# Both MLPs of a three-layer model by one level of Strassen's scheme

## The chip, the cores and the metric

The kernel runs on one core of a Trainium2 chip. The metric is the device time in microseconds of one execution of the whole program. It is written by hand in Bass: each engine (TensorE, VectorE, ScalarE, GpSimd, and SyncE, which only issues DMAs) has a program of its own, in a fixed order, and the engines wait for each other on semaphores. All data are fp32. Before the change the kernel takes 3924.77 us (median of three runs, 3924.21 to 3929.39).

## The reference

The model has 512 tokens of width 1,024. An RWKV-7 layer and an attention layer with forget gates each end with an MLP; a third layer (a delta rule, a latent attention and a mixture of experts) follows. Only the first two MLPs are changed:

```python
def sq_relu_mlp(h, w_up, w_down):
    return jnp.square(jax.nn.relu(h @ w_up)) @ w_down

h = modulate(rms_norm(x, norm_mlp_g[i]), sh2, sc2)
x = x + (1.0 + gt2) * sq_relu_mlp(h, mlp_up[i], mlp_down[i])
```

`w_up` is 1,024 x 4,096 and `w_down` 4,096 x 1,024.

## The kernel before

Activations lie transposed: `x3` (the residual stream, in X) and `h3` (the normed input, in H) are 8 tiles of 128 features x 512 tokens, and `hid` is 32 such tiles in the large SBUF array A. There are eight PSUM banks `BK` of 128 x 512.

`pe_mlp` has two halves. In the up half, output tile j takes 8 matmuls of 512 columns (`pe_proj`, line 505) into bank j % 4. ScalarE applies ReLU from the bank into `hid` (`ac_mlp`, line 1215), GpSimd squares the tile in place (`gp_mlp`). In the down half, eight output tiles in four pairs take 32 matmuls each. VectorE adds each to the residual with the gate `g1` in one instruction (`dv_mlp`, line 1227).

The weights come in pieces of 1 MB through a ring of five slots (`Ring`, line 186; `load`, line 272). `sp_mlp` issues them on SyncE in a fixed order; a load waits there until the reader of what its slot held before (TensorE, or VectorE for keys that begin with "md") has finished, and all later loads wait behind it.

Beside the MLP, generators are woven in turns (`woven`, line 96): the MLP's and those of the modulation vectors of the next layers (`sp_mod`, `dv_mod`, `pe_mod`). The latter multiply a vector by a 1,024 x 6,144 matrix in 12 groups of 512 columns (and by a 1,024 x 2,048 matrix in four more in the first MLP). VectorE does a group in two halves of four instructions of 512 columns; TensorE sums the rows with four matmuls of one column, for which it waits until VectorE has done the second half. VectorE takes a turn for each half group and a third without work; so do SyncE and TensorE.

Before an MLP lies a norm: ScalarE squares the eight residual tiles, GpSimd adds the squares (`gp_squares`), TensorE sums over partitions (`pe_squares`), ScalarE forms `rstd` (LN and EXP, after a table load), VectorE multiplies (`dv_norm`), ScalarE scales and shifts (`ac_normed`). After the second MLP two norms follow one another and are computed together (`ac_gates`, `gp_gates`, `pe_gates`, `dv_gates`; `V2_` is the second one's variance).

## Time and profile before

| | |
|---|---|
| Median of three runs | 3924.77 us |
| The profiled execution | 3922.38 us |
| Its span, first to last instruction | 3920.6 us |
| TensorE busy | 3655.2 us, 93% of the span |
| VectorE, ScalarE, GpSimd busy | 1054.0, 726.9, 334.9 us |
| Mean granted TensorE clock | 0.965 of full |
| First MLP, second MLP (TensorE's pieces of the chain) | 455.73 us, 453.38 us |
| DMA over the span | 452.68 MB, mean 115 GB/s |

The profile is one execution on the chip. Busy times of engines overlap. The chain that ended last is followed back from the last instruction to whatever released each step; time on it is time that sets the end. In a row of instructions, `out<-in` names the tiles (A, H, X, W, SM are SBUF arrays, `con` the constants, `bank` PSUM); L79, L70, L73, L76 and L87 are the helpers for matmul, TENSOR_TENSOR, TENSOR_SCALAR, SCALAR_TENSOR_TENSOR and activation. PEld is TensorE's weight load, which overlaps the matmuls. An fp32 matmul appears as two records. [...]

### The profile page before, as it was taken

The numbers are of one execution on the slowest core, as the hardware profiler recorded it, in microseconds if no ns is written. First come the engines' busy times: TensorE is split into PE (matmuls) and PEld (weight loads), VectorE is DVE, ScalarE is ACT, GpSimd is POOL, SyncE is SP. The second block draws the span as 40 slices with busy tenths as digits, with TensorE's granted clock in tenths as the row PEclk, the third lists the DMA queues.
The fourth block names the chain that finished last, engine by engine and source line by source line (L and its number), as shares of the span: only waits on it lengthen the run. The fifth ranks groups of instructions, "written<-read, shape, count | busy, mean of one in ns | idle before, by whom it ended". The sixth has DMA issues, their size and how long they took to land.

```text
span 3920.6 us, 50342 instructions
## 1 busy us (share of the span) xinstructions
PE 3655.2 (93%) x22738; PEld 1866.3 (48%) x22738; DVE 1054.0 (27%) x1939; ACT 726.9 (19%) x1419; POOL 334.9 (9%) x278
## 2 busy tenths in 40 slices
PE   6699998899999999999998999998898999899998
PEld 2255656444444446544444455557443444443443
DVE  4533334223212004232101344444112210200111
ACT  1132333200002114210001223223102220200001
POOL 0211110011001000011003101000000001200000
PEclk8899999899999999999998999999799999999999
DMA  8310001254433120144421111100010112399997
GB/s 293 91 34 24 25 12 35 86 172 167 144 119 106 55 76 22 40 154 161 160 77 51 48 34 33 34 23 13 32 57 27 39 33 99 128 407 409 409 409 284
DMA packets 285143, 452.68 MB, mean 115 GB/s; under 512 B 16576, under 2 KB 190912, under 8 KB 284544
## 3 DMA queue, kind: packets, MB, share of 16 engines
q1 hardware_dynamic: 284928, 449.45, 32.6%
q8 instruction: 179, 2.93, 0.3%
q14 instruction: 36, 0.29, 0.0%
HBM read 445.19 MB, written 4.19 MB: 115 GB/s over the span
## 4 chain that ended last, share of the span: by engine, by line
PE 87%; ACT 5%; DVE 3%; DMA 2%; issue 1%; SPq 0%; POOL 0%; POOLq 0%; DVEq 0%; ACTq 0%
PE bank L79 87%; ACT A L87 2%; DMA A<-in_w_up 1%; ACT SM L87 1%; DVE A L70 1%; DVE A L76 0%; DMA W<-in_w_up 0%; ACT L90 0%; ACT H L87 0%; ACT A L86 0%; SPq L93 0%; DVE X L76 0%; ACT X L87 0%; POOL SM L70 0%; DMA A<-in_x 0%
## 5 line engine op out<-in xcount | busy, mean ns | idle before, releaser
L79 PE MATMUL bank<-A,W 128*128 128x512 f32 (+3 forms) x2336 | 1063.3, 606 | 36.8 <-DMA W<-in_rw_g 18.4
L79 PE MATMUL bank<-H,W 128*128 128x512 f32 x2288 | 1041.5, 605 | 46.3 <-ACT SM L87 23.5
L79 PE MATMUL bank<-A 64*64 64x64 f32 (+6 forms) x12000 | 718.1, 248 | 48.6 <-ACT A L87 37.9
L79 PEld LDWEIGHTS bank<-A 64*64 64x64 f32 (+3 forms) x12000 | 549.7, 145 | 339.7 <-issue 152.0
L79 PEld LDWEIGHTS bank<-A,W 128*128 128x128 f32 (+3 forms) x2336 | 421.5, 189 | 567.4 <-issue 505.4
L79 PEld LDWEIGHTS bank<-H,W 128*128 128x128 f32 x2288 | 426.0, 192 | 556.0 <-issue 518.5
L87 ACT ACTIVATE A<-bank 128x512 f32<-128x512 f32 (+4 forms) x571 | 267.4, 472 | 1443.1 <-PE bank L79 1434.3
L79 PE MATMUL bank<-A,H 128*64 128x512 f32 (+1 forms) x1096 | 281.0, 595 | 11.8 <-ACT H L87 8.1
L76 DVE SCALAR_TENSOR_TENSOR SM<-W,cact,SM 128x512 f32<-128x512 f32 x245 | 201.1, 821 | 155.1 <-DMA W<-in_w_mod 62.7
L79 PE MATMUL bank<-W,H 128*64 128x512 f32 (+3 forms) x952 | 214.3, 488 | 21.2 <-ACT mods L87 12.5
L76 DVE SCALAR_TENSOR_TENSOR X<-bank,mods,X 128x512 f32<-128x512 f32 x104 | 77.8, 750 | 530.9 <-PE bank L79 528.5
L70 POOL TENSOR_TENSOR A<-A 128x512 f32<-128x512 f32 x94 | 104.3, 1109 | 1208.6 <-ACT A L87 505.6
L79 PEld LDWEIGHTS bank<-A,H 128*64 128x64 f32 (+1 forms) x1096 | 89.9, 140 | 176.3 <-issue 149.5
L87 ACT ACTIVATE SM<-X 128x512 f32<-128x512 f32 x56 | 35.0, 629 | 669.5 <-DVE X L76 656.8
L70 POOL TENSOR_TENSOR SM<-SM 128x512 f32<-128x512 f32 x42 | 55.3, 1316 | 1109.7 <-ACT SM L87 1108.9
L79 PEld LDWEIGHTS bank<-W,H 128*64 128x64 f32 (+1 forms) x952 | 90.2, 176 | 122.5 <-issue 98.4
L70 DVE TENSOR_TENSOR A<-bank,A 128x512 f32<-128x512 f32 (+2 forms) x67 | 45.2, 675 | 362.4 <-PE bank L79 359.2
L70 DVE TENSOR_TENSOR A<-bank,SM 128x512 f32<-128x512 f32 (+1 forms) x17 | 11.0, 686 | 403.2 <-PE bank L79 398.0
L87 ACT ACTIVATE A<-A 128x512 f32<-128x512 f32 (+1 forms) x161 | 92.7, 603 | 116.3 <-DVE A L73 78.7
L79 PE MATMUL bank<-A,con 128*128 128x512 f32 (+2 forms) x158 | 87.4, 642 | 16.4 <-ACT A L87 14.2
L87 ACT ACTIVATE H<-bank 128x512 f32<-128x512 f32 x56 | 31.8, 600 | 371.9 <-PE bank L79 348.5
L73 DVE TENSOR_SCALAR SM<-W,cact 128x512 f32<-128x512 f32 x35 | 21.0, 600 | 236.5 <-DMA W<-in_mod_w 110.8
(151 smaller groups left out, 1974.9 us busy)
## 6 DMA issues: line engine op xcount, KB each, us to landing
W<-in_mod_w SPq DMA_DIRECT2D x48, 1024.0 KB, 7.5
A<-in_w_gate SPq DMA_DIRECT2D x47, 1024.0 KB, 18.5
A<-in_w_up SPq DMA_DIRECT2D x42, 1024.0 KB, 18.5
A<-in_w_down SPq DMA_DIRECT2D x40, 1024.0 KB, 18.7
W<-in_mlp_up SPq DMA_DIRECT2D x32, 1024.0 KB, 5.8
W<-in_mlp_down SPq DMA_DIRECT2D x32, 1024.0 KB, 5.0
W<-in_w_mod SPq DMA_DIRECT2D x24, 1024.0 KB, 7.6
W<-in_w_down SPq DMA_DIRECT2D x24, 1024.0 KB, 18.4
```

Of the source, the lines that this page charges most:

```text
L70: return self.e.tensor_tensor(o, x, y, op)
L73: return self.e.tensor_scalar(o, x, s1, s2, op0, op1) if op1 is not None else self.e.tensor_scalar(o, x, s1, None, op0)
L76: return self.e.scalar_tensor_tensor(out=o, in0=x, scalar=s, in1=y, op0=op0, op1=op1, **kw)
L79: return self.e.matmul(o, l, r, start=start, stop=stop, skip_group_check=True)
L87: return self.e.activation(o, i, func, bias=bias, scale=scale)
```

## The change

Each product is cut into 2 x 2 blocks: of the weights by rows and columns, of the activations by features and tokens (`lo` and `hi` are tokens 0 to 255 and 256 to 511). Seven block products replace the eight of the plain scheme; each is the product of a sum of weight blocks and a sum of input blocks.

TensorE goes through 32 steps per MLP (`pe_seven`). In a step, each of seven products takes 4 matmuls of 128 x 128 weights by 256 columns into a bank of its own, in the order 1, 2, 6, 7, 5, 3, 4. In the up half a step finishes tiles j and j + 16 of `hid`; in the down half four steps accumulate, and finish tiles n and n + 4 of `x3`.

VectorE forms the weight sums S1 to S4 one step ahead (`dv_sums`, four instructions of 512 columns; the first of an MLP ahead of its norm), the input sums of the up half once (four of 1,024 columns), most of those of the down half (`dv_turns`, three of 1,024 columns, four times), and puts the products together (`dv_unite`: seven instructions of 256 columns for an up step, eleven for a down group). ScalarE copies product 1 from PSUM into UA and applies ReLU in place. GpSimd squares as before and forms the input sum hT2 (two of 1,024 columns, four times). A weight load is 1 MB as before, in two DMAs for an up step and four for a down step.

Around it: the squares of the norms after the MLPs are taken in the order in which tiles get done, at the end of the second MLP GpSimd instead of ScalarE makes all but one of the squares scaled by `final_g`, the constants array is five blocks of 128 columns shorter (dropped or merged), and two small sums use a broadcast column in place of a constant.

```diff
+        SEVEN = (1, 2, 6, 7, 5, 3, 4)
+        BANK = {1: 0, 2: 1, 3: 2, 4: 3, 5: 4, 6: 5, 7: 7}
...
+                for j in range(16):
+                    load(sp, ("mw", l, j), *[(1024 * n, (0, P), (8, 128), rows128(up[:, 2048 * n + 128 * j:2048 * n + 128 * j + 128])) for n in range(2)])
+                    yield
+                    yield
...
+        def pe_seven(pe, l, i, g, rhs, first, last, ready):
+
+            k, there = ring["mw", l, i]
+            pe.wait_ge(ring.sems[k], there)
+            for p in SEVEN:
+                if first and g:
+                    pe.wait_ge(*((s_ac, nac["r1", l, g - 1]) if p == 1 else (s_dv, ndv["ev", l, g - 1, p])))
+                if p in (3, 5, 6, 7):
+                    pe.wait_ge(s_dv, ndv["S", l, i])
+                    w = q4(SW[i % 2][{5: 0, 6: 1, 7: 2, 3: 3}[p]])
+                else:
+                    w = q4(quarter(l, i, {1: 0, 2: 1, 4: 3}[p]))
+                for kk in range(4):
+                    ready(p, kk)
+                    m = pe.mm(BK[BANK[p]][:, lo], w[:, kk, :], rhs[p][:, kk, :], first and kk == 0, last and kk == 3)
+                if p == 4:
+                    npe.mark_next("free", "mw", l, i)
+                m.then_inc(s_pe, npe("pr", l, i, p))
+                if p == 7:
+                    yield
...
+                rhs = {1: h3[:, 0:4, lo], 2: h3[:, 4:8, lo], 3: h3[:, 4:8, hi], 4: xT[3], 5: xT[0], 6: xT[1], 7: xT[2]}
+                for j in range(16):
+                    yield from pe_seven(pe, l, j, j, rhs, True, True, of_h)
+                    yield
...
+            for g in range(20):
+                if 1 <= g <= 16:
+                    relu(g - 1)
+                if g:
+                    ac.wait_ge(s_dv, ndv["ua", l, g - 1])
+                ac.wait_ge(s_pe, npe["pr", l, g if g < 16 else 16 + 4 * (g - 16) + 3, 1])
+                ac.act(UA, BK[BANK[1]][:, lo], COPY).then_inc(s_ac, nac("r1", l, g))
...
+        def dv_sums(dv, l, i):
+
+            k, there = ring["mw", l, i]
+            dv.wait_ge(ring.sems[k], there)
+            a11, a12, a21, a22 = [quarter(l, i, q) for q in range(4)]
+            S1, S2, S3, S4 = SW[i % 2]
+            if i >= 2:
+                dv.wait_ge(s_pe, npe["pr", l, i - 2, 3])
+            dv.tt(S1, a21, a22, ADD).then_inc(s_dv, ndv())
+            n1 = ndv.n
+            dv.tt(S3, a11, a21, SUB).then_inc(s_dv, ndv())
+            dv.wait_ge(s_dv, n1)
+            dv.tt(S2, S1, a11, SUB).then_inc(s_dv, ndv())
+            dv.wait_ge(s_dv, ndv.n)
+            dv.tt(S4, a12, S2, SUB).then_inc(s_dv, ndv("S", l, i))
...
+            dv.wait_ge(s_pe, npe["pr", l, i, 2])
+            quarter_of(2, UA, j, lo)
+            dv.wait_ge(s_dv, ndv.n)
+            dv.wait_ge(s_pe, npe["pr", l, i, 6])
+            dv.tt(UA, R(6), UA, ADD).then_inc(s_dv, ndv("ev", l, g, 6))
+            dv.wait_ge(s_dv, ndv.n)
+            dv.wait_ge(s_pe, npe["pr", l, i, 7])
+            dv.tt(VA, R(7), UA, ADD).then_inc(s_dv, ndv("ev", l, g, 7))
+            dv.wait_ge(s_dv, ndv.n)
+            dv.wait_ge(s_pe, npe["pr", l, i, 5])
+            dv.tt(UA, R(5), UA, ADD).then_inc(s_dv, ndv())
+            quarter_of(5, VA, j + far, hi)
...
+            quarter_of(3, UA, j, hi, done(j))
...
+            quarter_of(4, VA, j + far, lo, done(j + far))
...
+            dv.tt(hT3[:, K1, :], hid[:, K2, hi], hid[:, K1, hi], SUB).then_inc(s_dv, ndv("hT", l, c, 7))
+            dv.tt(hT1[:, K1, :], hid[:, K1, hi], hid[:, K1, lo], SUB).then_inc(s_dv, ndv("hT", l, c, 5))
+            dv.wait_ge(s_dv, ndv.n)
+            dv.tt(hid[:, K1, hi], hid[:, K2, lo], hT2[:, K1, :], SUB).then_inc(s_dv, ndv("hT", l, c, 4))
...
+                for i in range(32):
+                    if i == 16:
+                        dv_turns(dv, l, 0)
+                    if i < 31:
+                        dv_sums(dv, l, i + 1)
+                    if 16 <= i < 19:
+                        dv_turns(dv, l, i - 15)
+                    yield
+                    if i < 16:
+                        dv_unite(dv, l, i)
+                    elif i % 4 == 3:
+                        dv_unite(dv, l, 16 + (i - 16) // 4, g1)
+                    yield
...
+                gp.tt(SQA, SQA, sq, ADD).then_inc(s_gp, ngp())
+                gp.wait_ge(s_gp, ngp.n)
+                gp.ts(sq, sq, gain(n), gain(n), MUL, MUL).then_inc(s_gp, ngp())
+                gp.wait_ge(s_gp, ngp.n)
+                gp.tt(SQG, SQG, sq, ADD).then_inc(s_gp, ngp("sum", "final1", n) if n < 6 else ngp("sumg"))
```

## Rows read from the trace of the kernel before

**Rows 1.** The page: TensorE's busy time, and the chain that ended last by engine.
```profile
PE 3655.2 (93%) x22738; PEld 1866.3 (48%) x22738; DVE 1054.0 (27%) x1939; ACT 726.9 (19%) x1419; POOL 334.9 (9%) x278
...
PE 87%; ACT 5%; DVE 3%; DMA 2%; issue 1%; SPq 0%; POOL 0%; POOLq 0%; DVEq 0%; ACTq 0%
```
**Rows 2.** The chain in order of time, both MLPs: start, length, what, records (weight loads counted).
```profile
771.66 455.73 PE bank L79 x1144
...
1668.68 453.38 PE bank L79 x1120
```
**Rows 3.** Busy time by window, second MLP: length, each engine's busy time, clock, DMA share.
```profile
1669.00:1895.00 226.00, 226.00 (x580) 104.79 (x580) 71.92 (x94) 22.98 (x38) 34.15 (x31) 0.99 0.49 163
```
**Rows 4.** Groups of instructions by form, second MLP: count, busy, mean ns, idle before.
```profile
L79 PE MATMUL bank<-H,W 128*128 128x512 f32 x512 | 225.4, 600 | 3.2 <-ACT H L87 3.2
...
L76 DVE SCALAR_TENSOR_TENSOR SM<-W,cact,SM 128x512 f32<-128x512 f32 x84 | 68.1, 811 | 65.8 <-DMA W<-in_w_mod 62.7
L70 POOL TENSOR_TENSOR A<-A 128x512 f32<-128x512 f32 x38 | 43.2, 1137 | 207.9 <-ACT A L87 207.9
...
L79 PE MATMUL bank<-con,SM 128*128 128x1 f32 x96 | 11.4, 240 | 0.0
```
**Rows 5.** Timeline of TensorE in the second MLP, at its start and near its end.
```profile
1671.38 0.34 PEld L79 LDWEIGHTS bank<-H,W 128*128 128x128 f32 x1 [0.52 <-ACT H L87]
1672.23 0.34 PEld L79 LDWEIGHTS bank<-H,W 128*128 128x128 f32 x1 [0.52 <-issue]
...
2089.70 32.35 PE L79 MATMUL bank<-A,W 128*128 128x512 f32 x75
```
**Rows 6.** Timeline of weight loads, attention (384 and 256 columns) and experts (128 columns).
```profile
1528.90 0.51 PEld L79 LDWEIGHTS bank<-con 128*128 128x128 f32 x2
...
1531.01 0.41 PEld L79 LDWEIGHTS bank<-con 128*128 128x128 f32 x2
...
3419.89 4.21 PEld L79 LDWEIGHTS bank<-A 128*128 128x128 f32 x37
```
**Rows 7.** Groups of VectorE instructions by form, whole span.
```profile
L70 DVE TENSOR_TENSOR A<-bank,A 128x512 f32<-128x512 f32 x56 | 38.6, 690 | 259.0 <-PE bank L79 258.4
...
L76 DVE SCALAR_TENSOR_TENSOR A<-bank,A 128x128 f32<-128x128 f32 x56 | 19.5, 348 | 43.0 <-PE bank L79 43.0
...
L70 DVE TENSOR_TENSOR A<-A,bank 128x128 f32<-128x128 f32 x56 | 15.7, 280 | 11.5 <-PE bank L79 11.4
...
L76 DVE SCALAR_TENSOR_TENSOR H<-X,mods,SM 128x512 f32<-128x512 f32 x8 | 8.3, 1103 | 0.0
```
**Rows 8.** Timeline of the end of the second MLP.
```profile
2116.77 1.27 POOL L70 TENSOR_TENSOR SM<-SM 128x512 f32<-128x512 f32 x1 [45.58 <-ACT SM L87]
...
2122.09 0.75 DVE L76 SCALAR_TENSOR_TENSOR X<-bank,mods,X 128x512 f32<-128x512 f32 x1 [6.12 <-PE bank L79]
...
2126.87 0.69 DVE L76 SCALAR_TENSOR_TENSOR A<-bank,SM 128x512 f32<-128x512 f32 x1 [3.42 <-ACT SM L87]
...
2132.37 1.88 POOL L73 TENSOR_SCALAR X<-X,cols 128x512 f32<-128x512 f32 x1
```
**Rows 9.** DMA issues: source, count, KB each, median us from issue to landing.
```profile
W<-in_w_mod SPq DMA_DIRECT2D x24, 1024.0 KB, 7.6
...
W<-in_w_in SPq DMA_DIRECT2D x32, 512.0 KB, 5.2
...
con<-in_const SPq DMA_DIRECT2D x1, 1152.0 KB, 5.4
```
**Rows 10.** Timelines of VectorE and GpSimd where both work, second MLP.
```profile
1678.52 2.98 DVE L76 SCALAR_TENSOR_TENSOR SM<-W,cact,SM 128x512 f32<-128x512 f32 x3
...
1679.44 1.51 POOL L70 TENSOR_TENSOR A<-A 128x512 f32<-128x512 f32 x1 [20.66 <-ACT A L87]
```
**Rows 11.** Timeline of the gap ahead of the second MLP.
```profile
1662.83 0.75 DVE L76 SCALAR_TENSOR_TENSOR X<-bank,mods,X 128x512 f32<-128x512 f32 x1 [6.12 <-PE bank L79]
...
1667.00 4.90 DVE L70 TENSOR_TENSOR H<-X,SM 128x512 f32<-128x512 f32 x8 [3.01 <-ACT SM L87]
1667.72 5.75 ACT L87 ACTIVATE H<-H,mods 128x512 f32<-128x512 f32 x8 [0.76 <-DVE H L70]
```

## What I expect and why

> **What bounds the kernel now.** I read the page first. TensorE is busy for 93% of the span and carries 87% of the chain that ended last [rows 1], so the question for any stage is whether TensorE has a gap in it. The chain in order of time then shows both MLPs as one unbroken piece of TensorE work each: 455.73 us in the first, 453.38 us in the second [rows 2]. The busy time by window agrees: in 226 us of the second MLP TensorE is busy for 226 us at a granted clock of 0.99, VectorE for 71.9, ScalarE for 23.0, GpSimd for 34.2 [rows 3]. So the MLPs are TensorE time and nothing else, and the other engines have room.
>
> The records explain that time. Each fp32 matmul leaves two records. One MLP has 512 matmuls of 512 columns, 1,024 records (512 have the weights beside H, as many beside A), and 96 records of one column for the modulation rows [rows 4]. 75 records take 32.35 us, 0.429 us each after taking off the last one's tail [rows 5]. 1,024 x 0.429 = 439.3; the 96 small ones 11.4 [rows 4]; together 450.7. [...]
>
> **Part 1: fewer, shorter matmuls (removes time from TensorE).** Seven products of four matmuls in each of 32 steps are 896 matmuls of 256 columns, 1,792 records, against 1,024 of 512 columns. The price of a 256-column record is the key number. The MLP has none, but the attention stage has some: a weight load starts when the matmul ahead of it starts, so a pair of loads lasts one matmul and the last load (0.19): 0.41 - 0.19 = 0.22 for 256 columns, 0.51 - 0.19 = 0.32 for 384 [rows 6]. 37 loads with 128-column matmuls take 4.21 us, (4.21 - 0.19) / 36 = 0.112 each [rows 6], with a full 128x128 weight load behind every one. So the weight load hides under 0.112 us already, and at 256 columns the columns decide. Half of 0.429 is 0.2145; the row rounds to 0.22. [...] 1,792 x 0.216 = 387.1, so 52.2 less per MLP, **104.4 less in both**; bounds 384.4 (109.8 less) and 394.2 (90.2 less).
>
> **Part 2: the work VectorE gains, and whether it keeps up.** VectorE prices: 512 columns 0.690 and 128 columns 0.280 for TENSOR_TENSOR [rows 7], so 1.07 ns a column and 0.143 fixed: 256 columns 0.417, 1,024 columns 1.24. With a gate (SCALAR_TENSOR_TENSOR) 0.348 and 0.750 [rows 7, 8], so 0.48 for 256. A step must wait for its own result about 0.05 between dependent instructions.
> - Weight sums: 4 x 0.690 + 0.1 = 2.9 us a step.
> - Uniting the products of an up step: 7 x 0.417 + 6 x 0.05 = 3.2 us. Of a down group, every fourth step: 3 x 0.417 + 8 x 0.48 + 0.4 = 5.5 us.
> - Turns of the hidden tiles: 3 x 1.24 = 3.7 us, four times. Input sums: 4 x 1.24 = 5.0 us, once.
> - The modulation, as before: a half group is 0.5 + 3 x 0.81 + 0.1 = 3.0 us [rows 4], in two of three turns of the weaving.
>
> A step is 56 records, 12.1 us of TensorE. Three up steps with their two modulation groups' rows take TensorE 36.3 + 1.8 = 38.1 us; VectorE has 3 x (2.9 + 3.2) + 4 x 3.0 = 30.3 us. It is enough on average, but VectorE does these in a fixed order, and two of the sums begin with a wait. The ring has five slots, and seven loads go through it in three steps. The weights of step 3q+1 take the slot of step 3q-1, and those of 3q+2 the slot of 3q, so they are issued only at the end of the step before the one in which VectorE sums them. A load of this form (two DMAs of 512 KB) lands 5.2 us after issue [rows 9], with the second issue 5.9 us. Queued behind that wait on VectorE are a modulation half, the uniting of the running step and another half; TensorE waits for the last at its row matmuls, after four of seven products of the next step. That loop is 5.9 + 2.9 + 3.0 + 3.2 + 3.0 = 18.0 us; TensorE reaches the point after 0.9 + 12.1 + 6.9 = 19.9 us. It is covered with 1.9 us to spare. The banks are too: the second product of a step needs the first sum of the uniting at 0.9 + 12.1 + 1.7 = 14.7 us, and it is there at 12.2. UA is single, but ScalarE fills it about 2 us into a step, and VectorE comes to it 9 us in or later: nothing.
>
 I book **2 us per MLP, 4 in both**, bounds 0 and 10.
> [...]
>
> GpSimd itself has 2 x 1.14 us of squares in 12.1, plus the 4.6 in four steps; ScalarE 2 x 0.6 and a copy. Neither is near its limit. At the turn from up to down, TensorE's fourth product (hT3) is due 5.2 us into step 16; VectorE is through with step 15 and a modulation half 3.6 us in and makes hT3 by 4.9. Covered by 0.3 us; inside the 2 us above.
>
> **Part 3: the start of an MLP.** Now the first matmul follows the first normalised tile, and ScalarE delivers the eight tiles in 5.75 us, 0.72 apart [rows 11]. Products 1 and 2 need one tile for 2 records of 0.43 at the half clock, so ScalarE paces them, to 1673.9. Product 6 needs two input sums after the last tile: 1671.9 + 1.24, then 1673.5 + 1.3 = 1674.8. By then TensorE has done 16 records, 3.46 us of work, in 6.1 us: 2.7 lost, where before 3.0 were. The later sums are 1.24 apart against 1.73 per product: no stall. If the clock comes back 3 us later, because TensorE works with gaps here, 1.5 us more is lost. I book 1 us each, **2 in both**, bounds -1 and +4. The first weight sums (2.9 us) are put before the norm on VectorE; they begin after the last residual at 1663.6 and end at 1666.5, the gain takes 0.4, and VectorE is idle until 1667.0 [rows 11]: nothing. Without that cover they'd cost 2.9 each.
>
> **Part 4: the ends.** Tiles 3 and 7 now finish last, 1.73 us apart, instead of 6 and 7, 6.9 us apart. After the first MLP GpSimd's sum for tile 3 is ready 0.9 us after the last product and TensorE's closing matmul 2.7 us after, about when the table load ends as before: 0. After the second, GpSimd does three instructions in a row for it: 1.3 + 1.9 + 1.3 (an add and a scaling in [rows 8]), starting 0.45 us before the last product ends, so it is ready 4.1 us after; then ScalarE's square 0.7, table load 1.28, LN and EXP 1.3, and V2_ at 7.8 us after, against 4.8 before (2122.09 to 2126.87) [rows 8]. **3 us more**, bounds 1 and 5. The constants are 320 KB of 1,152 shorter, ahead of x on the same queue, at 5.4 us for the whole [rows 9]: **1 us less**, bounds 0 and 1.5. The attention's prefix sums and the gates' row sums keep their column counts: 0, bounds -1 and +1.
>
> **Sum.** -104.4 + 4 + 2 + 3 - 1 = -96.4. The profiled run was 3922.4 us (its span 3920.6 and 1.8 around it); it becomes 3826.0. The median of the runs lies 2.4 us above the profiled one, so I predict **3828 us**, 2.5% less. With all bounds at their ends one way or the other: 3812 to 3856.
>
> **Rivals.**
> - VectorE's loop is the longer one (late weights and GpSimd's lock together). For it: the 1.9 us of spare, a 1,024-column GpSimd sum that no row shows, landings of 7.6 us for w_mod on the same queue [rows 9]. If GpSimd's 10 us of work per three steps all blocked the two-input share of VectorE (20.6 of 38 us), the loop would gain 5.4 us, 3.5 more than the spare. In 5.3 loops of the up half that is 18.6 us per MLP less the 2 booked: 33 in both, 3861. Half of it is more likely, since VectorE is idle before the late sums: 3844. Against it: per-instruction means today (0.811 against 0.750) are 8% up, not 40%.
> - Slower than before: VectorE becomes the bound outright. The 96 us gained are 1.5 us for each of 64 steps; as only the 32 up steps are so loaded, VectorE must overrun TensorE by 3 us in each, 47 us for three steps against 30.3 of work: factor 1.55. The nearest row is 1.103 us for a gated instruction beside GpSimd, 1.47 times 0.750 [rows 7], while GpSimd worked without pause. With that factor and the 5.9 us waits added twice, 56 us against 38: 6 us a step, 32 x 6 = 192 less 96: 4021. It needs GpSimd busy all the time, and by the above it would be so for 27% of it (10.3 of 38 us).
> - The change doesn't save what it says: weight loads show when matmuls are 256 columns. Then a record costs 0.216 + 0.19, and the time is 3828 + 1,792 x 2 x 0.19 = 4509. The 0.112 us rows speak against it.
>
> **How the numbers follow.** Forecast 0.70; VectorE's loop 0.24; VectorE the bound 0.03; weight loads 0.01; 0.02 for something that takes the gain to within 0.2%. The range takes in the forecast with its bounds and the likelier half of the first rival: 3814 to 3855. Faster by over 0.2% (8 us, about what a measurement can tell from no change) 0.94, within 0.2% 0.02, slower 0.04.
>
> **What would show it.** Matmul records in the MLPs: 1,792 each, 0.216 apart. The pieces of TensorE work about 403 us long, with idle time between matmuls under 5 us. TensorE's idle time released by VectorE, in the first product after a row matmul or in product 6, would be the first rival; released by a DMA through VectorE's sums, late weights. VectorE busy near 270 us in each MLP. I'm wrong if records lie 0.22 or more apart or if the half clock shows up inside an MLP, not only in its first 7 us.

## The result and the profile after

The changed kernel takes 3866.02 us (median of four runs, 3862.52 to 3871.86) against 3925.59 us (3924.21 to 3929.39): a ratio of 0.985 with a 95% interval of 0.983 to 0.987. It is faster, but by 59.6 us where 97 were forecast. The profiled execution took 3866.58 us, its span 3864.8.

The page of the changed kernel, where [rows 1] stood for the one before:

```profile
PE 3565.7 (92%) x24280; PEld 2166.6 (56%) x24280; DVE 1406.3 (36%) x2523; ACT 735.9 (19%) x1452; POOL 389.6 (10%) x301
...
PE 82%; DVE 7%; ACT 5%; DMA 3%; issue 1%; POOL 1%; SPq 1%; POOLq 0%; DVEq 0%; ACTq 0%
```

TensorE's weight loads (PEld) overlap its matmuls (PE): 2166.6 and 3565.7 us are together more than the span of 3864.8. TensorE has 82% of the chain instead of 87%, and VectorE has 7% instead of 3%: the end is now set by VectorE in places. Which places, the groups by form of the second MLP show (answering [rows 4]):

```profile
L79 PE MATMUL bank<-A 128*128 128x256 f32 x704 | 161.8, 383 | 6.1 <-DVE A L70 6.1
...
L76 DVE SCALAR_TENSOR_TENSOR SM<-W,cact,SM 128x512 f32<-128x512 f32 x84 | 80.4, 957 | 3.8
...
L70 DVE TENSOR_TENSOR A<-bank,A 128x256 f32<-128x256 f32 x124 | 50.2, 421 | 23.9 <-PE bank L79 21.9
L70 DVE TENSOR_TENSOR A<-W 128x512 f32<-128x512 f32 x62 | 46.4, 790 | 103.8 <-PE bank L79 78.4 <-DMA W<-in_mlp_up 19.7 <-DMA W<-in_mlp_down 5.7
L70 POOL TENSOR_TENSOR A<-A 128x512 f32<-128x512 f32 x32 | 38.3, 1210 | 171.2 <-ACT A L87 171.2
...
L70 POOL TENSOR_TENSOR A<-A 128x1024 f32<-128x1024 f32 x8 | 20.8, 2594 | 0.6
...
L79 PE MATMUL bank<-con,SM 128*128 128x1 f32 x96 | 12.5, 251 | 3.1 <-DVE SM L76 3.1
```

The modulation instructions (SCALAR_TENSOR_TENSOR with W) have a mean of 0.957 us, against 0.811 in [rows 4]. The weight sums (`A<-W`) have 0.790; I had priced them at the 0.690 of [rows 7], which is a form with one bank as input, and e3_nogp below shows 0.686 for them where GpSimd does nothing. The uniting, which reads a bank and one SBUF tile, has 0.421 where I had 0.417. So the instructions with two SBUF inputs got slower, and those with one did not. TensorE waits for VectorE ahead of product 7 (6.1 us) and of the row matmuls (3.1 us).

Where the time went, by the starts and ends of TensorE's pieces in the profiled executions (us; "piece" is from the first to the end of the last 256-column record, or the chain's piece of [rows 2]; V2_ is the instruction of [rows 8] that starts when both norms' sums are there):

| | before | changed | forecast | off by |
|---|---|---|---|---|
| Start to first MLP | 771.66 | 769.26 | -1 | -1.4 |
| First MLP's piece | 455.73 | 419.93 | -49.2 | +13.4 |
| First MLP's end to second MLP's start | 441.3 | 448.2 | 0 | +6.9 |
| Second MLP's piece | 453.38 | 416.36 | -49.2 | +12.2 |
| Its end to V2_ | 4.8 | 20.0 | +3 | +12.2 |
| V2_ to the end | 1793.7 | 1791.0 | 0 | -2.7 |
| Sum | 3920.6 | 3864.8 | -96.4 | +40.6 |

The first row tells little: this stretch took 768.9 to 779.1 us in the profiled executions of the changed kernel and of the ten experiments, none of which edits it. The matmuls themselves are as forecast: the 896 of an MLP leave 1,792 records, two each (as the 512 before left 1,024, [rows 4]), and eight of them in a product take 1.89 us in the timelines below, seven distances of 0.216 and the tail of the last, 0.38. The 40.6 us are idle time and half clock around them (half clock: the granted clock is printed as 0.50, and records of 256 columns lie 0.43 us apart): 25.6 us inside the pieces, 12.2 at the second end, and what is left of the 6.9 between once the start and the last stretch (-1.4 and -2.7) are taken off.

**Inside the pieces.** TensorE's and VectorE's timeline where the up half turns to the down half, second MLP of the changed kernel:

```profile
1846.57 2.91 DVE L70 TENSOR_TENSOR A<-bank,A 128x256 f32<-128x256 f32 x7
1849.58 6.39 DVE L76 SCALAR_TENSOR_TENSOR SM<-W,cact,SM 128x512 f32<-128x512 f32 x4
1855.90 3.35 DVE L70 TENSOR_TENSOR A<-A 128x1024 f32<-128x1024 f32 x1
1859.18 1.21 DVE L70 TENSOR_TENSOR H<-A 128x1024 f32<-128x1024 f32 x1
...
1849.89 8.28 POOL L70 TENSOR_TENSOR A<-A 128x512 f32<-128x512 f32 x4 [11.96 <-ACT A L87]
...
1851.38 1.89 PE L79 MATMUL bank<-A 128*128 128x256 f32 x8
1859.40 3.75 PE L79 MATMUL bank<-A 128*128 128x256 f32 x8 [6.13 <-DVE A L70]
```

After step 15's uniting a modulation half of four instructions takes 6.39 us instead of 3.0, because GpSimd's four (two squares, two sums for hT2) run beside it. hT3 behind it takes 3.35 us instead of 1.21. TensorE idles 6.13 us, and its clock falls: the eight records after it take 3.75 us instead of 1.89, at a granted clock of 0.50 from 1859.40 to 1863.15 us, where it was 1.00 from 1851.40 to 1853.20. The chain names single instructions of such stretches:

```profile
1743.43 0.76 DVE SM L76
1744.21 1.42 DVE SM L76
1745.66 2.72 DVE SM L76
```

GpSimd's timeline beside them, a square and two 1,024-column sums:

```profile
1743.73 6.86 POOL L70 TENSOR_TENSOR A<-A 128x512 f32<-128x512 f32 x3 [0.62 <-ACT A L87]
```

0.76 is the instruction alone. The one that begins 0.5 us into GpSimd's square takes 1.42, the next, which runs beside a 1,024-column sum, 2.72: they wait 0.66 and 1.96 us.

**At the second MLP's end.** ScalarE, GpSimd, TensorE and VectorE in the changed kernel's timeline:

```profile
2043.48 0.38 ACT L87 ACTIVATE A<-bank 128x256 f32<-128x256 f32 x1 [47.96 <-PE bank L79]
2043.76 1.66 ACT L87 ACTIVATE SM<-X 128x512 f32<-128x512 f32 x3
2049.10 0.63 ACT L87 ACTIVATE SM<-X 128x512 f32<-128x512 f32 x1 [3.68 <-POOL A L70]
...
2044.49 0.77 POOL L73 TENSOR_SCALAR A<-SM,cols 128x512 f32<-128x512 f32 x1 [186.32 <-ACT SM L87]
...
2066.05 1.26 POOL L70 TENSOR_TENSOR A<-A,SM 128x512 f32<-128x512 f32 x1
...
2067.36 3.78 PE L79 MATMUL bank<-SM,con 128*128 128x512 f32 x4 [13.62 <-POOL SM L1855]
...
2073.76 0.69 DVE L76 SCALAR_TENSOR_TENSOR A<-bank,SM 128x512 f32<-128x512 f32 x1 [17.10 <-PE bank L79]
```

ScalarE's first square comes right behind the last copy of product 1 (2043.48), for which it has waited 47.96 us, though tiles 0, 4, 1, 5, 2 and 6 had long been done. GpSimd begins its chain at 2044.49 and ends at 2067.3, which is 13.6 us after the last product (2053.74) where I had 4.1. From there to V2_ it is 6.5 us where I had 3.7: TensorE's first four closing records, after its 13.62 us of idle time, take 3.78 us at a granted clock of 0.50, and ScalarE, with its table load done, waits for them.

### The profile page after: what moved, and what is told of

Its sections match the earlier page's. It is cut to its first block, busy times and chain, and to the rows that moved or that the text cites. A ratio compares the mean times of both kernels' runs of the same rounds, so it can differ in the third digit from the quotient of the medians.

```text
span 3864.8 us, 54421 instructions
## 1 busy us (share of the span) xinstructions
PE 3565.7 (92%) x24280; PEld 2166.6 (56%) x24280; DVE 1406.3 (36%) x2523; ACT 735.9 (19%) x1452; POOL 389.6 (10%) x301
## 4 chain that ended last, share of the span: by engine, by line
PE 82%; DVE 7%; ACT 5%; DMA 3%; issue 1%; POOL 1%; SPq 1%; POOLq 0%; DVEq 0%; ACTq 0%
PE bank L79 82%; ACT A L87 2%; DVE A L70 2%; DVE SM L76 2%; DMA A<-in_w_up 1%; ACT SM L87 1%; DMA W<-in_mlp_up 1%; ACT H L87 1%; SPq L93 1%; DVE X L76 1%; POOL SM L70 1%; DMA W<-in_w_up 0%; DVE A L76 0%; ACT A L86 0%; ACT L90 0%
## 5 line engine op out<-in xcount | busy, mean ns | idle before, releaser
L79 PE MATMUL bank<-A 64*64 64x64 f32 (+7 forms) x13408 | 1039.7, 261 | 59.2 <-ACT A L87 38.1
L79 PEld LDWEIGHTS bank<-A 64*64 64x64 f32 (+3 forms) x13408 | 816.5, 149 | 388.8 <-issue 151.2
L79 PE MATMUL bank<-A,W 128*128 128x512 f32 (+4 forms) x2336 | 855.1, 513 | 36.8 <-DMA W<-in_rw_g 18.4
L79 PE MATMUL bank<-H,W 128*128 128x512 f32 (+1 forms) x1776 | 716.4, 549 | 45.0 <-ACT SM L87 23.5
L79 PEld LDWEIGHTS bank<-H,W 128*128 128x128 f32 x1776 | 332.3, 194 | 334.3 <-issue 285.4
L70 DVE TENSOR_TENSOR A<-bank,A 128x256 f32<-128x256 f32 (+2 forms) x315 | 145.6, 475 | 402.1 <-PE bank L79 394.5
L70 POOL TENSOR_TENSOR A<-A 128x512 f32<-128x512 f32 (+1 forms) x104 | 145.6, 1409 | 1133.8 <-ACT A L87 429.6
L70 DVE TENSOR_TENSOR A<-W 128x512 f32<-128x512 f32 x128 | 95.6, 788 | 197.3 <-PE bank L79 116.2
L76 DVE SCALAR_TENSOR_TENSOR X<-bank,mods,X 128x512 f32<-128x512 f32 (+1 forms) x120 | 81.2, 679 | 198.9 <-PE bank L79 195.5
L70 DVE TENSOR_TENSOR A<-bank,W 128x512 f32<-128x512 f32 x80 | 55.3, 691 | 107.8 <-PE bank L79 107.0
```

What stands on the lines that cost most here:

```text
L70: return self.e.tensor_tensor(o, x, y, op)
L76: return self.e.scalar_tensor_tensor(out=o, in0=x, scalar=s, in1=y, op0=op0, op1=op1, **kw)
L79: return self.e.matmul(o, l, r, start=start, stop=stop, skip_group_check=True)
```

## The experiments

The theories: **A**, GpSimd's instructions lock VectorE's two-input ones. **B**, weights that land late set VectorE's loop. **C**, too much VectorE work is queued at the turn from up to down. **D**, ScalarE's order holds the squares back at the ends. Each run's "now" is its median, with the ratio to the kernel before and its interval; "less" is against the 3866.02 us of the changed kernel. The kernel before, run again beside each group of experiments, had medians of 3923.9 (e1 to e4), 3923.7 (e5 to e8) and 3921.5 us (e9, e10), against 3925.6 beside the changed kernel. So differences of medians carry 2 to 4 us from that alone, and each ratio's interval is 5 to 8 us to either side: those of the single repairs e1_tail, e3_nogp and e8_ht2 overlap with that of the changed kernel. The finer reading is the length of TensorE's pieces in the profiled executions, set side by side at the end of this section.

**e1_tail: the last copy on VectorE.**

```diff
-            for g in range(20):
+            for g in range(19):
...
-            dv.wait_ge(s_ac, nac["r1", l, g])
+            if g == 19:
+                dv.wait_ge(s_dv, ndv["ua", l, g - 1])
+                dv.wait_ge(s_pe, npe["pr", l, i, 1])
+                dv.e.tensor_copy(UA, R(1)).then_inc(s_dv, ndv())
+                dv.wait_ge(s_dv, ndv.n)
+            else:
+                dv.wait_ge(s_ac, nac["r1", l, g])
```

> The changed kernel with one edit: the last of the 20 copies of product 1 from PSUM into UA (group 19) is made by VectorE instead of ScalarE. Theory (ScalarE's order): in the changed kernel that copy waits for product 1 of step 31 and holds the squares of all eight tiles behind it, so GpSimd begins its chain of 3.6 us per tile only at 2044.5. With it gone the squares run as tiles get done, V2_ comes about 8 us after the last product instead of 20, and the time falls by 12 us at the second MLP's end and 1 to 2 at the first's: about 3852 us. Rival (GpSimd's three instructions per tile are slow by themselves, or wait for something else): the chain starts earlier but ends less than 3 us earlier: 3863 or more.

Now 3853.13 us (0.982, 0.980 to 0.984): 12.9 less. The squares start when tiles are done, and V2_ comes 10.1 us after the last product (2047.31) instead of 20.0:

```profile
2002.01 0.63 ACT L87 ACTIVATE SM<-X 128x512 f32<-128x512 f32 x1 [2.51 <-POOL A L70]
2046.44 0.63 ACT L87 ACTIVATE SM<-X 128x512 f32<-128x512 f32 x1 [43.80 <-DVE X L76]
2048.00 0.63 ACT L87 ACTIVATE SM<-X 128x512 f32<-128x512 f32 x1 [0.93 <-DVE X L76]
2050.67 0.72 ACT L87 ACTIVATE SM<-X,cols 128x512 f32<-128x512 f32 x1 [2.04 <-POOL SM L1861]
```

The chain there ends with TensorE's eight closing records and V2_:

```profile
2050.69 6.64 PE bank L79 x8
...
2057.43 0.70 DVE A L76
```

At the first end the next norm's first output comes 5.3 us after the last product instead of 7.5 (before: 4.9). The two ends give back 9.9 + 2.2 = 12.1 us, and D holds.

**e2_turn: the turn ahead of the modulation half.**

```diff
-                    if i == 16:
-                        dv_turns(dv, l, 0)
...
                         dv_unite(dv, l, i)
+                        if i == 15:
+                            dv_turns(dv, l, 0)
```

> The changed kernel with one edit: the input sums of the first down step (dv_turns of c = 0) are done right after the uniting of step 15, ahead of the modulation half that lies between. Theory (VectorE's order at the turn): the idle times of TensorE ahead of step 16's fourth product (4.4 us in the first MLP, 6.3 in the second) come from hT3 standing behind a modulation half that GpSimd stretches to 6.4 us; with them go the half-clock records that follow. 6 to 8 us less per MLP, 3852 us. Rival (GpSimd's lock alone): the turns themselves now meet GpSimd's squares and hT2 and are stretched, the idle time shrinks by 3 us per MLP at most: 3860.

Now 3868.31 us (0.986, 0.984 to 0.988): no gain. Both expectations miss. hT3 is now in time, but the modulation half stands behind the turn and TensorE waits for it at the row matmuls, in the second MLP 6.79 us at step 16 instead of 6.13 for hT3, in the first 9.0 us at the start of step 17 instead of 4.2 + 2.8 at steps 16 and 17:

```profile
1856.92 6.96 DVE L76 SCALAR_TENSOR_TENSOR SM<-W,cact,SM 128x512 f32<-128x512 f32 x4
...
1863.94 1.87 PE L79 MATMUL bank<-con,SM 128*128 128x1 f32 x8 [6.79 <-DVE SM L76]
```

So exchanging the two doesn't help: TensorE needs both within one step. That it is their sum which counts is argued here, and tested by e5_pause.

**e3_nogp: GpSimd out of the MLPs.**

```diff
...
                     ac.act(hid[:, t, :], hid[:, t, :], ACT.Relu).then_inc(s_ac, nac("up", l, t))
+                for t in (j, j + 16):
+                    ac.wait_ge(s_ac, nac["up", l, t])
+                    ac.act(hid[:, t, :], hid[:, t, :], SQUARE).then_inc(s_ac, nac("sq", l, t))
...
-                    gp.tt(hid[:, t, :], hid[:, t, :], hid[:, t, :], MUL).then_inc(s_gp, ngp("sq", l, t))
...
-                    gp.tt(hT2[:, K1, :], hid[:, K2, hi], hid[:, K1, hi], SUB).then_inc(s_gp, ngp())
-                    gp.wait_ge(s_gp, ngp.n)
-                    gp.tt(hT2[:, K1, :], hT2[:, K1, :], hid[:, K1, lo], ADD).then_inc(s_gp, ngp("hT2", l, c))
...
+            if c:
+                dv.wait_ge(s_dv, ndv.n)
+                dv.tt(hT2[:, K1, :], hT3[:, K1, :], hid[:, K1, lo], ADD).then_inc(s_dv, ndv("hT2", l, c))
```

> The changed kernel with GpSimd taken out of both MLPs: ScalarE squares the hidden tiles after ReLU, VectorE makes hT2 (two instructions of 1,024 columns in step 8 for the first, one in each later turn). Theory A (GpSimd's instructions lock VectorE's two-input ones): VectorE's modulation instructions go back to a mean of 0.79 us or less from 0.96, its half groups to 3.0 us from up to 6.4, TensorE's idle time inside the MLPs (12 and 10 us) falls to under 3 each, and the half-clock records after it (4 and 6 us lost) go: 25 us less, about 3841. Theory B (weights that land late set VectorE's loop): the waits for the weights stay and only 8 us go: 3858.

Now 3856.14 us (0.983, 0.981 to 0.985): 9.9 less, nearer to B's number than to A's. But the profile has what A said. VectorE in the second MLP:

```profile
L76 DVE SCALAR_TENSOR_TENSOR SM<-W,cact,SM 128x512 f32<-128x512 f32 x84 | 63.1, 752 | 3.8
...
L70 DVE TENSOR_TENSOR A<-W 128x512 f32<-128x512 f32 x62 | 40.0, 686 | 110.7 <-PE bank L79 76.9 <-DMA W<-in_mlp_up 28.1 <-DMA W<-in_mlp_down 5.6
```

0.957 went back to 0.752 and 0.790 to 0.686, 23.7 us of VectorE's time in this MLP (80.4 - 63.1 and 46.4 - 40.0). The idle times at steps 4, 9, 12 and 13 all but went (none over 0.5 us is left there), though VectorE's waits for late weights grew from 19.7 to 28.1 us: A holds for the up half, and B doesn't. What stays is the turn: 5.3 us at step 17 in the first MLP, 2.8 at step 18 in the second, and half-clock records behind each. A had expected idle times under 3 us in each MLP, so this part of it misses.

```profile
998.28 1.87 PE L79 MATMUL bank<-con,SM 128*128 128x1 f32 x8 [5.25 <-DVE SM L76]
```

The pieces are 413.1 and 407.5 us, 15.7 less together, more than the 9.9 of the medians.

**e4_free: weights loaded 5.2 us earlier.**

```diff
-            for p in SEVEN:
+            early = 1 <= i < 15
+            for p in ((1, 2, 6, 4, 7, 5, 3) if early else SEVEN):
...
-                if p == 7:
+                if p == (4 if early else 7):
                     yield
```

> The changed kernel with the products of steps 1 to 14 in the order 1, 2, 6, 4 | 7, 5, 3: the last product that reads the loaded weights is the fourth instead of the seventh, so a slot of the ring is free 5.2 us earlier; row matmuls stay after the fourth product. Theory B (late weights): the waits of VectorE for mlp_up (11 of them, 43 us) shrink to a few, and TensorE's idle times after the fourth products of steps 4, 9, 12, 13 (4 us in the first MLP, 3.5 in the second) go with their half-clock records; the one at step 16 stays: 10 us less, 3856. Theory A (GpSimd's lock alone): the same idle times stay, as the stretched half groups stand right before the row matmuls: 3864 or more.

Now 3863.38 us (0.985, 0.983 to 0.986): within 3 us of the changed kernel. VectorE's waits in the second MLP (total, times, longest), first the changed kernel, then this one:

```profile
DVE A L70 <- DMA W<-in_mlp_up: 19.7, 6, 5.7
```

```profile
DVE A L70 <- DMA W<-in_mlp_up: 3.9, 4, 1.8
```

16 us of waiting went and the piece is 415.96 us instead of 416.36. At step 9 the idle time even grew, from 1.7 to 2.9 us; the mean of the modulation instructions is 1.020 us here, so they met GpSimd more. In the first MLP the idle time at step 12 fell from 2.3 to 0.5 us and the piece by 1.2. B falls: what late weights cost here lies within the noise of the pieces.

**e5_pause: no modulation at the turn.** The modulation streams of SyncE, TensorE and VectorE rest for 8 turns, so their weight loads and row matmuls rest too, and go on afterwards. The edit wraps the three streams of each MLP alike:

```diff
+def rested(stream, at, n):
+    for _ in range(at):
+        next(stream)
+        yield
+    yield from idle(n)
+    yield from stream
...
+        REST0, REST1 = 31, 30
...
-            sp_mlp(sp, "1", sp_mod(sp, "mod2", a["w_mod_2"], 6144))
+            sp_mlp(sp, "1", rested(sp_mod(sp, "mod2", a["w_mod_2"], 6144), REST1, 8))
```

> The changed kernel with one edit: the modulation streams rest for 8 turns of the weaving from turn 31 (first MLP) and 30 (second), that is from the end of step 15 to the middle of step 19, on SyncE, TensorE and VectorE alike, and go on after. Theory C (too much VectorE work in steps 16 to 18: three turns of 3.7 us, three sums of 2.9 and up to five modulation halves against 12.1 us of TensorE a step): TensorE's idle times at steps 16 and 17 (7.3 us in the first MLP, 6.3 in the second) and the half-clock records behind them go, 8 us less per MLP: 3850. Those at steps 4, 9, 12, 13 stay. Theory A (GpSimd's lock alone, whatever is queued): the turn of step 16 still meets GpSimd's last squares and sums, 3.4 us instead of 1.2 each, and half of the idle time stays: 3858.

Now 3844.58 us (0.980, 0.978 to 0.981): 21.4 less, the largest single gain. No idle time over 0.3 us is left at steps 14 to 20 of either MLP; the pieces are 411.6 and 406.1 us, 18.6 less together. The idle times at steps 4, 9, 12 and 13 stay (0.5 to 2.8 us). GpSimd still stretches VectorE's instructions at the turn, but TensorE no longer waits for them:

```profile
1839.83 3.25 DVE L70 TENSOR_TENSOR A<-A 128x1024 f32<-128x1024 f32 x1
1843.01 3.44 DVE L70 TENSOR_TENSOR A<-W 128x512 f32<-128x512 f32 x2
```

C holds: without the queued modulation the lock costs nothing at the turn, and without the lock (e3_nogp) the queue still does. In the changed kernel both act there, so the 18.6 us are not the queue's alone.

**e8_ht2: which of GpSimd's instructions.** Only the hT2 sums moved, as in e3_nogp, with VectorE waiting for GpSimd's squares. GpSimd's eight sums per MLP become five on VectorE, as hT3 already holds the difference that the last three pairs need.

```diff
-                    gp.tt(hT2[:, K1, :], hid[:, K2, hi], hid[:, K1, hi], SUB).then_inc(s_gp, ngp())
-                    gp.wait_ge(s_gp, ngp.n)
-                    gp.tt(hT2[:, K1, :], hT2[:, K1, :], hid[:, K1, lo], ADD).then_inc(s_gp, ngp("hT2", l, c))
...
-            dv.wait_ge(s_gp, ngp["hT2", l, c])
+            dv.wait_ge(s_gp, ngp["sq", l, 4 * c + 19])
...
+            if c:
+                dv.wait_ge(s_dv, ndv.n)
+                dv.tt(hT2[:, K1, :], hT3[:, K1, :], hid[:, K1, lo], ADD).then_inc(s_dv, ndv("hT2", l, c))
...
+                    if i == 8:
+                        dv.wait_ge(s_gp, ngp["sq", l, 19])
+                        dv.tt(hT2[:, 0:4, :], hid[:, 16:20, hi], hid[:, 0:4, hi], SUB).then_inc(s_dv, ndv())
+                        dv.wait_ge(s_dv, ndv.n)
+                        dv.tt(hT2[:, 0:4, :], hT2[:, 0:4, :], hid[:, 0:4, lo], ADD).then_inc(s_dv, ndv("hT2", l, 0))
```

> The changed kernel with only the hT2 sums moved from GpSimd to VectorE (two in step 8, one in each later turn); GpSimd keeps the squares. GpSimd's 1,024-column sums (2.6 us, up to 2 us of wait for a VectorE instruction behind each) are gone, its squares (1.04 us, 0.66 us of wait each) stay. If the long ones are the larger part of the lock, the mean of the modulation instructions falls from 0.96 to 0.85 us and TensorE's idle times at steps 4, 12, 13 go, 5 us less: 3861; if the squares are, the mean stays above 0.9 and the time is within 3 us of 3866. VectorE has 1.2 us more at three of the four turns, which may lengthen the wait at step 17.

Now 3852.00 us (0.982, 0.981 to 0.984): 14 less, which the medians can't tell from e3_nogp. The pieces are 416.3 and 407.5 us. In the second the modulation mean is still 0.885, but the time is that of e3_nogp (407.5): the two 1,024-column sums per four steps were the harmful part of the lock there, the squares are covered. In the first they are not quite: 1.3 us of idle time at step 9 and half clock behind it stay, and the piece is 3.2 us longer than e3_nogp's. The first expectation had the direction, and less than half of the size (5 us).

**e7_lessmod: less VectorE work.** This kernel leaves out five of the eight instructions of each modulation group, so its result is incomplete; it serves only to time the rest.

```diff
                     for j in range(4):
+                        if key != "mod0" and not (j == 3 or hf == j == 0):
+                            continue
```

> The changed kernel with 5 of the 8 VectorE instructions of each modulation group of the two MLPs left out (the modulation vectors of the second and third layer are then incomplete); loads, slots and TensorE's row sums stay. VectorE has 4.1 us less work per group, GpSimd's work and the landing of weights are as they were. If the amount of VectorE's work decides (its own instructions, stretched or not), no idle time of TensorE over 1 us is left in the MLPs after the start: 11 to 14 us less per MLP, 3841. If late weights decide, the waits stay: 3860 or more.

Now 3848.23 us (0.981, 0.979 to 0.982): 17.8 less. VectorE waits 43.6 us for `mlp_up` in the second MLP, more than twice as long as in the changed kernel, and the piece is 400.5 us with no idle time after the start:

```profile
DVE A L70 <- DMA W<-in_mlp_up: 43.6, 9, 5.6
```

In the first (411.6 us) 5.3 us stay at steps 16 and 17, where two of the turn's instructions of 1,024 columns take 3.37 us each beside GpSimd instead of 1.22. The pieces are 24.2 us shorter together; the profiled execution lost 15.6 of that again ahead of the first MLP and behind the second, in stretches that the edit leaves alone. In the second MLP the amount of VectorE work decides, and late weights don't; in the first both the stretched instructions and the queue behind them (2.73 us ahead of step 17's row matmuls) still make TensorE wait.

**e6_all: the three repairs together**: the diffs of e1_tail, e3_nogp and e5_pause in one kernel, and nothing else.

```diff
-            for g in range(20):
+            for g in range(19):
...
+                    ac.act(hid[:, t, :], hid[:, t, :], SQUARE).then_inc(s_ac, nac("sq", l, t))
...
+def rested(stream, at, n):
```

> The changed kernel with three edits together: VectorE makes the last copy of product 1 (as in e1_tail), GpSimd is out of the MLPs (as in e3_nogp), the modulation streams rest for 8 turns (as in e5_pause). If the three causes (GpSimd's lock, VectorE's work at the turn from up to down, ScalarE's order at the end) are all there is, TensorE's pieces are 402 to 406 us each with no idle time over 1 us after the start, the end of the second MLP gives back 12 us, and the time is 3866 - 12 - 2 x 13 = 3828, near the forecast. If late weights matter in themselves, idle times at steps 9 to 13 of 1 to 3 us stay in each MLP and the time is 3834 to 3840.

Now 3825.96 us (0.975, 0.974 to 0.977): 40.1 less, as expected, and near the 3828 that I had forecast for the change without these repairs. Busy time by window in the second MLP's up half:

```profile
1630.00:1830.00 200.00, 200.00 (x965) 176.88 (x964) 146.96 (x261) 39.17 (x77) 0.00 (x0) 1.00 0.62 184
```

TensorE is busy for 200 of 200 us at full clock, with VectorE at 147. The pieces are 411.0 and 400.3 us, where 402 to 406 without any idle time over 1 us were expected; the first has one of 3.5 us left at step 28.

**e9_rest6 and e10_free: the last corner.** e9_rest6 is e6_all with the first MLP's rest cut from 8 turns to 6, on SyncE as shown and on TensorE and VectorE alike; e10_free is that with e4_free's diff on top of it.

```diff
-            sp_mlp(sp, "0", rested(chain(sp_mod(sp, "modk", a["kv_mod_w"], 2048), sp_mod(sp, "mod1", a["mod_w1"], 6144)), REST0, 8))
+            sp_mlp(sp, "0", rested(chain(sp_mod(sp, "modk", a["kv_mod_w"], 2048), sp_mod(sp, "mod1", a["mod_w1"], 6144)), REST0, 6))
```

> e6_all with the rest of the first MLP shortened from 8 turns to 6, so that the last modulation group's row matmuls no longer follow a down group's uniting (5.8 us of VectorE) and a late weight sum. In e6_all that cost the one idle time left: 3.5 us at step 28 and 1.8 us of half clock behind it. Expected: the first MLP's piece falls from 411 to 406 us, the second stays at 400, time 3821. If the half clock and idle time only move to another step: 3826 again.

> e9_rest6 with the slots freed 5.2 us earlier as in e4_free. Late weights still make VectorE idle for some 50 us before sums in e6_all. If they matter once the lock and the work at the turn are gone, another 2 to 4 us go; if VectorE's idle time before them is covered, as TensorE's unbroken pieces in e6_all's second MLP say, the time is the same as e9_rest6 within 2 us.

Now 3823.46 us (0.975, 0.974 to 0.976) and 3822.27 us (0.975, 0.973 to 0.976). The first MLP's piece is 405.5 us in one and 403.9 in the other, the second 400.3 in both, so e9_rest6 did in its profile what was expected. By their times the two kernels can't be told apart, nor either from e6_all: the ratios are 0.9751 and 0.9745 against 0.9753. The second MLP of e9_rest6:

```profile
1619.00:2018.00 399.00, 399.00 (x1886) 351.98 (x1885) 242.62 (x403) 49.66 (x96) 18.73 (x16) 0.99 0.48 143
```

**Side by side**, one profiled execution each (us; the time to V2_ counts from the end of the last product):

| | First piece | Second piece | To V2_ |
|---|---|---|---|
| before | 455.7 | 453.4 | 4.8 |
| changed | 419.9 | 416.4 | 20.0 |
| e1_tail | 422.6 | 412.7 | 10.1 |
| e2_turn | 421.7 | 415.8 | 20.2 |
| e4_free | 418.7 | 416.0 | 20.1 |
| e3_nogp | 413.1 | 407.5 | 19.3 |
| e8_ht2 | 416.3 | 407.5 | 19.6 |
| e5_pause | 411.6 | 406.1 | 19.9 |
| e7_lessmod | 411.6 | 400.5 | 19.0 |
| e6_all | 411.0 | 400.3 | 8.9 |
| e9_rest6 | 405.5 | 400.3 | 8.9 |
| e10_free | 403.9 | 400.3 | 8.8 |

e1_tail touches only the last step of an MLP, and its pieces differ from the changed kernel's by 2.7 and 3.7 us: read differences of this size as noise.

## Why the prediction was wrong

The direction, the main term and the mechanism of the gain were right. What failed is the price of keeping up: Part 2 booked 4 us for both MLPs, and steps 1 to 31 lost 32 us (16.0 in each, against e10_free's). Part 4 booked 3 us for the second end, and it cost 15.2. All costs together were booked at 8 us net (4 + 2 + 3 - 1), and 48.6 was measured: the span fell by 55.8 us, against the 104.4 of the main term. The time lies 11 us above the range. My own sign of being wrong, half clock inside an MLP, showed up. Step by step:

- **Part 1, the records: right.** 0.216 us each, no weight load shows. With the side costs removed a piece is 400.3 us; 453.38 - 52.2 is 401.2. No row of before shows the 0.216 of the sum; they give 0.2145 (half of 0.429) and 0.22 for 256 columns. It is the changed kernel that shows it: a product's eight records take 1.89 us, 7 x 0.216 and the tail of 0.38.
- **Part 2, the price of GpSimd's lock: mis-sized.** I took 0.6 us per square from the one meeting in [rows 10], and 1 to 2 us for the long sums. Measured are 0.66 beside a square and 1.96 beside a long sum, so a half group that meets all four of GpSimd's takes 6.4 us instead of 3.0: 3.4 us, against a spare of 1.9. In the changed kernel's MLPs all 40 modulation instructions that began while one of GpSimd's ran ended 0.55 us after it: the one of 2.72 us, for example, behind a 1,024-column sum of 2.7 us, and 1.96 us of it were waiting. That only VectorE's instructions with two SBUF inputs wait, as the "two-input share" of the first rival has it, no row of before shows; the changed kernel does (0.957 us against 0.752 in e3_nogp, but with a bank as one input 0.421 against 0.422 in e6_all). The spare was also computed for the steps with late weights; the real coincidence is around the end of each fourth step, where the long sums come. e3_nogp, without GpSimd, shortens the pieces by 15.7 us. The range's bound of 10 us for both MLPs was too tight.
- **Part 2, the turn: the step that failed most, left out of the sum.** I checked one deadline there (hT3, 4.9 against 5.2 us) and took a modulation half as 3.0 us. I didn't add up what VectorE has queued in steps 16 to 18. Two turns, a sum and two halves are 3.7 + 2.9 + 3.7 + 3.0 + 3.0 = 16.3 us against 13 for TensorE, at the unstretched prices of the text. The lock stretched them further: the half ahead of hT3 took 6.39 us. e5_pause, whose pieces are 18.6 us shorter, shows what queue and lock cost there together; e3_nogp, with 5.3 and 3.4 us of idle time left at steps 16 to 18, that the queue costs something by itself; e2_turn, that the other order doesn't help.
- **Inside the pieces, the clock: not in the sum.** I had half clock only at the start. It came back behind idle times inside an MLP (at step 9, 12 or 16). Of the 16.0 us that steps 1 to 31 lost in each MLP, some 12 and 10 are idle time and the other 4 and 6 half clock. (The pieces are only 25.6 us over the forecast, as 4 us were booked and undisturbed pieces, e10_free's, are 2.5 us shorter together than the rest of the sum.)
- **Part 3: right in size.** Step 0 takes 14.9 us instead of 12.1, so it loses 2.8 us, where I had 2.7 and before 3.0: there seven records from 1668.7 to 1674.7 us lay 0.85 us apart, at a granted clock of 0.51, instead of 0.429.
- **Part 4, the second end: the start of the chain was wrong, and its last link.** I let GpSimd start on tile 3 with all earlier tiles summed. ScalarE's program has the copy for group 19 ahead of the squares, so all of them wait for product 1 of the last step; a list of what is queued behind that added wait on ScalarE would have shown it. GpSimd is through 9.5 us later than I had. From there I let ScalarE's table load end last, but TensorE's four closing records at half clock (3.78 us) do: 2.7 us more. Together 12.2 us. Repaired, V2_ came 8.8 to 10.1 us after the last product, where I had 7.8. The same order cost 2.2 us at the first end, which I booked at 0.
- **Between the MLPs** 4.3 us more remain (6.9 less 2.6). From the norm's first output to the second MLP the changed kernel took 440.5 us, the ten experiments 436.1 to 439.6 and the kernel before 436.4, with a granted clock of 0.96 in the first and 0.97 in the last. No experiment edits this stretch, and I leave it open.
- **The sum's ends.** The upper end adds up to 3855, not 3856; the range that I gave, 3814 to 3855, isn't touched by it.

The first rival was the likely direction of the error and rightly priced at 3844 to 3861 for its own mechanism, but I gave it 0.24 and let the range end at its half. It named late weights as a partner of the lock, and e4_free speaks against that part. It also had the lock spread over the whole up half, while more than half of the idle time in the MLPs lies at the turn. No single cause makes up the 40 us. By the pieces, removing the lock alone gives 15.7 us, resting at the turn alone 18.6, and both together (e6_all) 25.0: less than their sum of 34.3, since a stretched half at the turn belongs to both. The two ends give 12.1 alone and 13.3 in e6_all. How much of the 25.0 is the lock's and how much the queue's isn't settled by these runs.

## What to carry to other kernels

When an engine with spare time takes on work with deadlines, add up its queue for the worst window of the schedule, not for the average step: here it was 16.3 us of VectorE work against 13 us of TensorE's. When a wait is added to an engine in program order, list what stands behind it up to the next stage; a copy of 0.38 us held back two norms, for 12 us in all. And keep VectorE's work with two SBUF inputs away from long GpSimd instructions: replacing GpSimd's eight 1,024-column sums per MLP by five on the busier VectorE made the two pieces 12.5 us shorter.

## What the hardware did that I had not expected

A VectorE instruction with two SBUF inputs waited for the rest of the GpSimd instruction that was running: 0.76 us alone, 1.42 beside a 512-column square, 2.72 beside a 1,024-column sum. There was little in between: of the second MLP's 84 modulation instructions 64 took 0.75 us, 17 between 1.41 and 1.57, and three 2.71 or 2.72. GpSimd waits as well: its four took 8.28 us beside the modulation half, the squares 1.34 and 1.48 us and the long sums 2.67 each, where 1.04 and 2.35 are what they took with VectorE idle. VectorE's TENSOR_TENSOR with a bank as one input stayed at 0.421 us in the changed kernel and 0.422 in e6_all, where GpSimd does nothing. GpSimd's TENSOR_SCALAR with two column operands took 0.77 us for 512 columns at the second end; the 1.88 us of [rows 8], on which I priced it, was taken beside VectorE's two-input instructions.

Inside the MLPs TensorE's granted clock fell from 1.00 to 0.50 behind shorter idle times than I had expected. After 6.13 us of idle time at step 16 of the second MLP eight records took 3.75 us instead of 1.89. At step 9 of the same MLP TensorE was idle for 1.73 us (until 1756.34), did eight one-column row matmuls and some products at full clock, and then ran at half clock; the windows give PE's busy time, the other engines', and the granted clock:

```profile
1756.50:1758.60 2.10, 2.10 (x14) 1.97 (x15) 1.96 (x6) 0.00 (x0) 0.00 (x0) 0.99 1.07 313
1758.70:1761.00 2.30, 2.30 (x7) 1.85 (x6) 0.71 (x3) 1.42 (x3) 1.48 (x2) 0.50 1.11 322
```

It was not always so: 2.75 us of idle time at step 17 of the first MLP, and the same 1.73 us at step 9 in e1_tail, were followed by full clock. Where half clock followed, 5 to 13 records lay 0.43 us apart instead of 0.216, so such a wait cost its own length and 1 to 3 us more.
